# Narrow blocks moved between the last wide ones, one block of program for both stages, and tiles turned without TensorE

### Which function is being tuned?

```python
q_a, k_a, v_a, z_a, q_i, k_i, w_i, qkv_b, z_b, a_b, b_b = _split_proj(h @ w_in)
o_a = _dsa_attention(...)            # indexer, top-k mask, softmax attention, 2 kv heads
o_a = o_a * jax.nn.silu(z_a)
conv_out = jax.nn.silu(_causal_conv(qkv_b, conv_state, conv_w))   # q, k, v of 8 heads
# gated delta rule, in blocks of 64 tokens:
a_mat = jnp.where(strict, jnp.einsum('bnhid,bnhjd->bnhij', kb, k) * decay, 0.0)
sol = lax.linalg.triangular_solve(a_mat + eye, rhs, ...)
v_new = u_n - w_n @ s
o = qg_n @ s + qk_n @ v_new
s = s * jnp.exp(gl_n) + kd_n.T @ v_new
y = x + jnp.concatenate([o_a, rmsnorm(o_b) * jax.nn.silu(z_b)], axis=-1) @ w_out
```

### What was edited?

Three things are changed together.

The three early late blocks stand in the list of projection blocks, ahead of the value blocks of heads 5, 6 and 7, with their weights in the ring of the projection and their sums side by side in one bank. The two stages stand in one block of program with no barrier between them, and waits on single semaphores take its place.

Keys, values and the attention's values are turned by VectorE in squares of 32 x 32 during the projection, and stored tokens first into a second scratch, four stores of 32 partitions with runs of 32 numbers for each block and four small ones for the sample's tokens; the second stage loads them from there. Blocks of values are no longer stored features first. TensorE turns only the two tiles of queries of a head. GpSimd writes each 16 x 16 block of the inverse a second time with rows and columns swapped, and eight more small loads a head put these into U16, which the products read. Buffers, banks and the places of steps in a segment follow, and the output weights load into other buffers. The indentation of moved bodies is left out of this diff:

```diff
+    early = {H - EARLY_LATE + n: ("late", n, LATE_FROM[kind] + j * P) for n, (kind, j) in enumerate(LATE[:EARLY_LATE])}
     order = [("keys", 0, C_KI), ("kv", 0, C_K)]
     order += [("index", j, C_QI + j * P) for j in range(8)]
@@ -77,9 +80,10 @@
         order += [("conv", j, C_B + (H + j) * P), ("own_conv", j, C_B + j * P)]
     for j in range(H):
+        order += [early[j]] if j in early else []
         order += [("conv", H + j, C_B + (2 * H + j) * P)]
     return order
...
-LATE_BANKS = [7, 3, 5] + [(1, 7)[n % 2] for n in range(RAMP_LATE - EARLY_LATE)] + [7] * (len(LATE) - RAMP_LATE)
+LATE_BANKS = [7] * EARLY_LATE + [(3, 7)[n % 2] for n in range(RAMP_LATE - EARLY_LATE)] + [7] * (len(LATE) - RAMP_LATE)
...
-        with nc.Block() as block:
-            @block.sync
-            def _(sp):
+        def project_sync(sp):
...
                 sp.wait_ge(wide_steps, 6 * len(WIDE))
-                load_values(sp, scratch, R, v_loaded)
-                load_late(LATE_RAW)
+            sp.wait_ge(nat_stored, 16 * NAT_STORES * (H + 1))
+            sp.wait_ge(nat_cleared, 3)
+            load_natural_keys(sp, scratch, R, keys_nat_loaded, 0)
+            load_natural_values(sp, scratch, R, values_nat_loaded, 0)
+            sp.wait_ge(values_stored, 16 * NAT_STORES)
                 sp.dma_start(K["kT"], scratch["wide"][1:1 + KV, :, 0:TOK].rearrange("n p t -> p n t")).then_inc(attention_loaded, 16)
-                for m in range(LATE_RAW + 1, NCH * EARLY_LATE + LATE_RAW - 1):
-                    load_late(m)
+            for kv in range(KV):
+                sp.dma_start(K["vN"][:, :, kv, :], scratch["natural"][2 * H + kv, 0:NT, :, :].rearrange("n t f -> t n f")).then_inc(v_loaded, 16)
+                sp.dma_start(K["vS"][:, kv, :], scratch["natural"][2 * H + kv, NT, 0:DEC_T, :]).then_inc(v_loaded, 16)
...
+            pool.wait_ge(wide_steps, 6 * len(WIDE))
+            for place in (*R["natk"], R["natv"]):
+                pool.memset(place[:, NT, :], 0.0).then_inc(nat_cleared, 1)
...
+                if kind == "keys" or j < KV:
                     act.dma_start(scratch["wide"][w, :, 0:TOK], flat).then_inc(wide_stored, 16)
+                else:
+                    act.wait_ge(values_turned, j - KV + 1)
+                    store_natural(act, 2 * H + j - KV, ybuf, oy[0], values_stored)
...
+            def store_natural(act, n, of, tail, stored):
+
+                for b in range(P // BLOCK):
+                    rows = slice(b * BLOCK, (b + 1) * BLOCK)
+                    to = scratch["natural"][n, 0:NT, :, rows].rearrange("n (b t) f -> t (n b) f", t=BLOCK)
+                    act.dma_start(to, of[rows, 0:SEQ].rearrange("t (b f) -> t b f", f=BLOCK)).then_inc(stored, 16)
+                    act.dma_start(scratch["natural"][n, NT, 0:DEC_T, rows], tail[(b + 1) * BLOCK - DEC_T:(b + 1) * BLOCK, 0:BLOCK]).then_inc(stored, 16)
...
-                    act.wait_ge(convolved, w - FIRST_CONV + 1)
-                    nc.scalar.activation(ybuf[:, :], ybuf[:, :], ACT.Silu).then_inc(silued, 1)
+                j = w - FIRST_CONV
+                act.wait_ge(y_turned, j + 1)
+                for of in (ybuf[:, :],) * (j < H) + (ynat,):
+                    nc.scalar.activation(of, of, ACT.Silu).then_inc(silued, 1)
                     count[0] += 1
                     act.wait_ge(silued, count[0])
+                if j < H:
                     act.dma_start(scratch["wide"][w, :, :], ybuf[:, :]).then_inc(wide_stored, 16)
+                store_natural(act, j, ynat, ynat[:, SEQ:], nat_stored)
...
-                    if o < 2:
+                out = narrow_bank[o % 2][:, 0:width]
+                if kind == "late":
+                    pe.wait_ge(sums_out, 1)
+                    out = bank[LATE_BANKS[BLOCKS[s][1]]][:, BLOCKS[s][1] * OWN:(BLOCKS[s][1] + 1) * OWN]
+                elif o < 2:
...
-                pe.wait_ge(narrow_out, len(NARROW))
-                pe.wait_ge(sums_out, 1)
-                for n in range(EARLY_LATE):
-                    for c in range(NCH):
-                        late_chunk(pe, n, c, bank[LATE_BANKS[n]][:, 0:OWN], own, late_raw, late_loaded, late_steps_done)
...
+            def turn_values(n):
+
+                dve.wait_ge(evacuated, 3 * (1 + KV + n + 1))
+                if n:
+                    dve.wait_ge(values_stored, 16 * NAT_STORES * n)
+                V.transpose(ybuf[:, 0:SEQ], flat[:, 0:SEQ])
+                V.transpose(oy[0][:, 0:BLOCK], flat[:, TOK - BLOCK:TOK]).then_inc(values_turned, 1)
...
+                dve.wait_ge(convolved, j + 1)
+                dve.wait_ge(rel_done, len(units))
+                if j:
+                    dve.wait_ge(nat_stored, 16 * NAT_STORES * j)
+                V.transpose(ynat[:, 0:SEQ], ybuf[:, 0:SEQ])
+                V.transpose(ynat[:, SEQ:], ybuf[:, CONV_OUT - BLOCK:]).then_inc(y_turned, 1)
...
+def load_natural_keys(eng, scratch, R, loaded, h):
+
+    to = R["natk"][h % 2]
+    eng.dma_start(to[:, 0:NT, :], scratch["natural"][h, 0:NT, :, :].rearrange("n t f -> t n f")).then_inc(loaded.sem, 16)
+    eng.dma_start(to[0:DEC_T, NT, :], scratch["natural"][h, NT, 0:DEC_T, :]).then_inc(loaded.sem, 16)
...
+                    sp.dma_start(scratch["block_u"].rearrange("t b r c -> (t b) r c"), block_a[:, :, :]).then_inc(inverse_out.sem, 16)
+                    wait(sp, inverse_out, h, 32)
 
-                    wait_before(sp, t16_turned, h, 2)
                     wait_before(sp, t4_ready, h, 4)
                     wait_before(sp, step_done, h, len(SOLVES))
                     for b in range(DIAGS):
                         rows = slice(b * DIAG, (b + 1) * DIAG)
+                        sp.dma_start(U16[rows, :, rows], scratch["block_u"][0:NT, b, :, :].rearrange("t r c -> r t c")).then_inc(t16_loaded.sem, 16)
+                    for b in range(DIAGS):
+                        rows = slice(b * DIAG, (b + 1) * DIAG)
                         sp.dma_start(T16[rows, :, rows], scratch["block_t"][:, b, :, :].rearrange("t r c -> r t c")).then_inc(t16_loaded.sem, 16)
...
+                    wait(sp, kv_scaled, h, 2)
+                    if h == 0:
+                        sp.wait_ge(nat_stored, 16 * NAT_STORES * 2 * H)
+                    if h + 1 < H:
+                        load_natural_values(sp, scratch, R, values_nat_loaded, h + 1)
+                    if h + 2 < H:
+                        wait(sp, keys_nat_loaded, h + 1, 32)
+                        load_natural_keys(sp, scratch, R, keys_nat_loaded, h + 2)
...
+                project_gpsimd(pool)
...
+                    wait(pool, inverted, h, INVERSE_STEPS)
+                    pool.tensor_copy(block_a[:, :, :], block_t[:, :, :].rearrange("p r c -> p c r")).then_inc(inverted.sem, 1)
...
                 def natural(h, i):
-                    if i == 0:
-
-                        wait_before(act, kv_scaled, h, 2)
                         wait_before(act, inverse_norms, h, 2)
                     turned(act, "N_turn", h, i)
-                    if i == N_PAIRS - 1:
-                        for k in range(OWN_TILES):
-                            square_sum(h, 2 * i - 2 + k, quad(turn_bank("N_turn", h, i))[:, 2 + k, :], TILES + k)
-                        copy(nat[:, NT, :, :], quad(turn_bank("N_turn", h, i))[:, 0:2, :]).then_inc(out_of("N_turn", h, i), 1)
-                        return
-                    copy(nat[:, 2 * i:2 * i + 2, :, :].rearrange("p t n c -> p (t n) c"), quad(turn_bank("N_turn", h, i))).then_inc(out_of("N_turn", h, i), 1)
-                    if i:
-                        read_out(act, "N_turn", h, i - 1)
-                        for t in (2 * i - 2, 2 * i - 1):
-                            square_sum(h, t, nat[:, t, 0, :], t)
+                    of = quad(turn_bank("N_turn", h, i))
+                    square_sum(h, 0, of[:, 0, :], TILES)
+                    if h:
+                        wait(act, squares, h, 0)
+                    do(sq[:, 1, :], of[:, 1, :], ACT.Square, accum_out=ssq[:, 0, TILES + 1:TILES + 2]).then_inc(out_of("N_turn", h, i), 1)
...
                 def head_squares(h, _k):
-                    read_out(act, "N_turn", h, N_PAIRS - 2)
-                    read_out(act, "N_turn", h, N_PAIRS - 1)
-                    for n, t in enumerate((NT - 2, NT - 1, NT)):
-                        square_sum(h, SLOTS - 3 + n, nat[:, t, 0, :], t)
+                    wait(act, keys_nat_loaded, h, 32)
+                    read_out(act, "N_turn", h, 0)
+                    for t in range(TILES):
+                        square_sum(h, 1 + t, natk[h % 2][:, t, :], t)
...
-                def first(h, g):
-                    lo, hi = QUADS[g]
-                    wait(act, t16_turned, h, g + 1)
-                    if g == 0:
-                        wait_before(act, x6_done, h, 2)
-                    copy(TU[:, lo:hi, 1, :], quad(f_banks(h, "first")[g % 2])[:, 0:hi - lo, :]).then_inc(u_first.sem, 1)
...
                 def natural(h, i):
```

(175 more changed lines are left out.)

1033 lines of the change are left out of this document (473 added, 560 removed).

### What does the profiler show before the change?

One profiled execution on the slowest core, in us unless ns is written; L12 is line 12 of the kernel. 1 busy time (PEld: TensorE's weight loads), 2 busy tenths in 40 slices (PEclk: granted clock), 3 DMA queues, 4 the chain that ended last, 5 costly groups with the idle time before them and its releaser, 6 DMA issues. The chain is left out here.

```text
span 1126.0 us, 18862 instructions; the slowest of 8 cores (1103.8 to 1126.0 us)
## 1 busy us (share of the span) xinstructions
PE 1036.9 (92%) x7503; PEld 969.4 (86%) x7503; DVE 534.8 (47%) x988; ACT 311.8 (28%) x770; POOL 306.8 (27%) x445
## 2 busy tenths in 40 slices
PE   4987999999999999999999679899999997898996
PEld 4787767899999999999999568799898896688896
DVE  4740044325888888433443204335545555753323
ACT  5710133211111111112211025425425336331102
POOL 3510011121111221222222022661554554540001
PEclk9999999999999999999999869899999998999999
DMA  7538601423344444322123756554344412137831
GB/s 215 183 105 197 167 29 31 97 61 97 97 104 106 108 104 101 83 78 71 67 70 98 173 139 165 167 172 123 107 101 132 127 50 63 32 88 228 246 130 42
DMA packets 80316, 128.20 MB, mean 114 GB/s; under 512 B 28236, under 2 KB 34900, under 8 KB 80100
## 3 DMA queue, kind: packets, MB, share of 16 engines
q1 hardware_dynamic: 63444, 93.54, 30.4%
q10 hardware_dynamic: 16784, 33.46, 10.6%
HBM read 111.30 MB, written 15.66 MB: 113 GB/s over the span
## 5 line engine op out<-in xcount | busy, mean ns | idle before, releaser
L548 PE MATMUL big<-hH,wL 128*128 128x344 f32 (+1 forms) x960 | 312.3, 325 | 3.8 <-POOL wL L376 3.8
L550 PE MATMUL big<-hH,wH 128*128 128x344 f32 (+1 forms) x960 | 309.4, 322 | 0.0
L549 PE MATMUL big<-hL,wH 128*128 128x344 f32 (+1 forms) x960 | 308.4, 321 | 0.0
L548 PEld LDWEIGHTS big<-hH,wL 128*128 128x128 f32 x960 | 181.4, 189 | 8.7 <-POOL wL L376 4.9
L549 PEld LDWEIGHTS big<-hL,wH 128*128 128x128 f32 x960 | 181.5, 189 | 0.1
L550 PEld LDWEIGHTS big<-hH,wH 128*128 128x128 f32 x960 | 181.4, 189 | 0.0
L376 POOL TENSOR_TENSOR wL<-late_raw,wH 128x512 fp32r<-128x512 f32 x56 | 75.5, 1349 | 319.2 <-ACT wH L400 319.2
L913 PE MATMUL big<-own,late_raw 128*128 128x144 f32 x768 | 116.3, 300 | 24.6 <-DMA late_raw<-in_w_in 22.8
L913 PEld LDWEIGHTS big<-own,late_raw 128*128 128x128 f32 x768 | 105.6, 201 | 30.4 <-DMA late_raw<-in_w_in 24.3
L687 DVE TENSOR_TENSOR region<-big,inv_rms 128x344 f32<-128x344 f32 (+1 forms) x47 | 24.0, 518 | 178.5 <-PE big L550 164.4
L1401 ACT ACTIVATE window<-big 128x512 f32<-128x512 f32 (+3 forms) x125 | 59.7, 485 | 170.8 <-PE big L1634 46.9
(11 more groups left out here) (280 smaller groups left out, 1712.4 us busy)
## 6 DMA issues: line engine op xcount, KB each, us to landing
late_raw<-in_w_in SPq DMA_DIRECT2D x114, 256.0 KB, 4.7
late_raw<-in_w_in ACTq DMA_DIRECT2D x81, 256.0 KB, 3.4
region<-in_w_in SPq DMA_DIRECT2D x49, 256.0 KB, 4.6
window<-in_w_out SPq DMA_DIRECT2D x18, 512.0 KB, 8.0
wide_scratch<-region ACTq DMA_DIRECT2D x16, 521.5 KB, 5.7
region<-in_x_T SPq DMA_DIRECT2D x16, 520.0 KB, 5.3
window<-wide_scratch SPq DMA_DIRECT2D x10, 521.5 KB, 4.5
region<-in_w_out SPq DMA_DIRECT2D x10, 512.0 KB, 8.1
```

The costliest lines, as they stand in the source:

```text
L548: pe.matmul(o, wL[m % 2][:, k, :], hH[:, kk, a:b], start=first, stop=False)
L549: pe.matmul(o, wH[m % 2][:, k, :], hL[:, kk, a:b], start=False, stop=False)
L550: last = pe.matmul(o, wH[m % 2][:, k, :], hH[:, kk, a:b], start=False, stop=end)
```

### How fast was the old version?

| | |
|---|---|
| median of 3 runs | 1122.05 us (1121.62 to 1123.57) |
| profiled execution's own time | 1127.82 us, span 1126.0 us on core 7 |
| cores, spans | 1103.8 to 1126.0 us, mean granted clock 0.974 to 0.983 |
| TensorE busy | 1036.9 us, 92%, 7503 matmuls |
| VectorE, ScalarE, GpSimd busy | 534.8, 311.8, 306.8 us |
| DMA | 80316 packets, 128.20 MB, of them 28236 under 512 B |

### What happened to the run time?

The edit cost 1.3% of the run time.

The changed kernel takes 1135.38 us (median of 21 runs), the kernel before in the same job 1123.57 us: a ratio of 1.013 (95% interval 1.0109 to 1.0152), so about 15 us slower; the ratio leaves out the executions in which a die ran at a lower clock, the medians do not, and times below go by the ratio. The profiled execution has a span of 1131.9 us on core 3.

The account below looks back on a forecast made before the run. The prediction took TensorE to bound the kernel almost everywhere. About 52 us could go, 10 us were taken off that, and 1122 - 42 gave 1080 us, range 1055 to 1115, with chance 0.88 of faster.

Parts of the forecast that it names:

- the way to the slow side: Projection: a natural store taking 30 us holds VectorE about 7 us per value block; about 1150 us; chance of slower 0.09.
- 39.4 us of turns come off a stage in which TensorE is the limit.: TensorE's turns removed: 27.3 us for keys and values, 9.4 us for the inverse, 2.7 us for the attention's values.
- The inverse's 64 turns: Second stage: removing these turns from TensorE was to save 9.4 us.
- 144 turns of keys and values: Of 160 turns at line 1565, 0.19 us each, these were to leave TensorE, 27.3 us.
- Most of the 12.4 us idle between the stages can go.: 630 to 650 us: narrow blocks run between wide blocks with weights there early, so most of TensorE's 12.4 us idle goes.
- The 10 us that were taken off: Allowance for head 0's wait for natural tiles, the inverse's longer chain, and segments limited by VectorE or ScalarE.
- VectorE's turns fit: VectorE's 36 turns of 1,024 columns or less, some 20 us by estimate, fit its free time, 187 us in the projection.
- The moved narrow blocks found their weights in time: Three narrow blocks keep 96 matmuls, 14 us, but run between wide blocks where weights are there early.

### Why was the prediction wrong?

I forecast 1080 us, 42 us faster; it came out about 15 us slower. The main cause is a term that the sum did not have.

**ScalarE's time to issue the stores (the main cause).** The prediction priced the stores of turned tiles by when they land, and took VectorE's wait for a landed store as the way to the slow side. They land in 3.3 us, and TensorE lost its time elsewhere. 144 small stores are issued from ScalarE's program, in order with its work: 111 to 117 us in all by core, 5.0 to 9.0 us for a block of eight and 8.0 to 11.8 us for the last, at a cost that the prediction put at nothing. For the two attention value blocks the eight issues stood between two wide blocks, ahead of the split of the next block's weights, of which ScalarE makes the high and GpSimd then the low part. TensorE, which had had 2 us of idle time in 430 us there, stood idle for 12.2 us in three waits for these parts, and its granted clock was 0.95 over 130 us. With only those two blocks' stores moved to the third of the four chunks of weights of the next wide block, the kernel took 0.9973 of the kernel before in place of 1.013: 17.6 us, more than the whole loss. The other 128 stores stayed as they were, and the projection then ended at 642.0 us, about 1 us from what the kernel before and the moved narrow blocks add up to (629.1 and 11.6): in the projection it was the place of 16 issues, not the sum of 144.

**"39.4 us of turns come off a stage in which TensorE is the limit."** This term was too large, and that is the second step that failed. It took busy time over count, 0.19 us for a turn of keys and values and 0.15 us for the others. That busy time holds overlap with the next instructions and, for part of the turns, a low clock and waits. By the time from one start to the next the 226 turns were 28 us in the trace of the kernel before (median over the cores), and 25 us at the 0.11 us that a turn takes where nothing holds it up. TensorE's busy time fell by 24 us between the kernel before and the one with the two stores moved.
- The inverse's 64 turns: no gain that can be told. The longer way (a GpSimd copy, another store, eight more small loads a head) made TensorE wait 5.4 to 14.7 us by core for the inverse's loads; with the turns put back and the longer way taken out the kernel took 1.0116 of the kernel before, against 1.013, the difference known to some 5 us.
- Of the 144 turns of keys and values, 108 are for heads 2 to 7. With as many added again the kernel took 5 us more by the ratios (2 to 8), for 12 us of TensorE's time. Idle time in the stretch did not fall.
- The other 36 are for heads 0 and 1. Added again they cost 10 us, more than the 4 to 7 us that they could take: 5 us in the stretch where they stand, and the rest came with a lower granted clock in the heads behind, 0.94 in place of 0.97.

**"Most of the 12.4 us idle between the stages can go."** It did not. From the last wide matmul to head 1's products TensorE was idle for 25.8 us in place of 16.1. The waits for late weights did shrink, 13.3 to 6.1 us, but 13.1 us of waiting for head 0's matrix, which VectorE makes from a decay that ScalarE computes, and 3.5 us for the attention's keys came in their place (means over the cores). The narrow blocks had filled time in which head 0's chain runs, and ScalarE issues the last block's stores for 8.0 to 11.8 us ahead of head 0's decay. Where each value block went out in two long stores, issued in 1.0 us and landing the values in the wrong order, TensorE waited 5.9 us for head 0's matrix (mean over the cores) and was idle for 19.5 us. So some 6 of the 10 us more are the stores' issue; the rest is head 0's chain and the loads of keys and natural tiles (a DMA share of 0.82 to 1.04 there), which no run separates.

**The 10 us that were taken off for all this** were far too little: with the main cause taken away the change still gains only 0.27%, 3 us (1 to 5), of the forecast 42. Of the missing 39 the trace of that kernel shows 11 to 15 us in the price of the turns, 22 us between the stages (10 us more idle time in place of 12 less), and 5 us more idle time from head 7's products to the end, where TensorE waits 3.2 us for the last inverse's loads, which it had not done, and somewhat longer for output weights and VectorE; the forecast had no term for that. These sums are from single executions and add up only roughly.

**What held.** VectorE's turns fit: 1.25 us for 1,024 columns, 25 us in all where 20 had been estimated, and its busy time rose by 8 us. The moved narrow blocks found their weights in time: their place in the projection cost 10 to 13 us (it ended at 638.8 to 642.0 us in the three kernels with the two stores moved, against 629.1 us), about what their matmuls take.

The Trainium skill (Perfetto Trace Analysis, What "DMA-bound" means) counts the issuing engine's sequencer as a place of its own where a kernel can be DMA-bound, when its track is solid with DMA slices; these slices are the time to generate descriptors, not to move data. The trace agrees that this time is apart from landing, 5.0 to 6.2 us of slices for a block against 3.3 us to landing. ScalarE's track was not solid, with some 10% of the span in these slices; what cost time was where two groups of them stood. The Trainium skill (DMA: Bandwidth & Descriptors, Specifications) asks for pieces of at least 512 bytes for the full rate of a transfer. No run here tests that rate. Eight issues of such pieces held ScalarE for 3.0 to 3.9 us in place of 5.0 to 6.2, with a quarter of the number of pieces, so size and number are not told apart.

### What carries over to other kernels?

Price a DMA twice: when it lands, and for how long the engine that issues it is held; then ask what stands next in that engine's program. A store split in eight belongs behind work that others wait for, or, which was not tried here, on a queue that feeds nobody.

Price work on a pipelined engine by the time from its start to the start of what follows it, not by busy time over count: here 0.11 us against 0.15 to 0.19 for a turn, 12 us in a sum of 39. Putting idle work back is a cheap way to measure such a price, if the stretch, its idle time and its granted clock are read as well as the total. At the seam where this pipeline fills, TensorE's spare work covered head 0's chain, and moving it ahead opened a gap, with a granted clock of 0.50 in it.

### What was not expected of the hardware?

- How long an issue holds ScalarE depends on what was issued just before. The first of a group of eight, 1,024 pieces of 128 bytes, took 0.31 to 0.33 us in most value blocks; the same issue later in the group 0.4 to 1.5 us, 0.8 us as a median. A 2 KB store right behind it took 0.58 us and more, and 4.88 us once while the DMA share was near 1. An issue of 1,024 pieces of 512 bytes at the head of its group took 0.37 to 0.39 us.
- In a stretch in which TensorE worked for 1.84 of 10 us, most of it in one wait of 11.5 us, the granted clock was 0.50 (1.2 GHz). With turns added in heads 0 and 1, core 6 had a granted clock of 0.81 from 690 to 800 us with TensorE busy for 106.6 of these 110 us, while core 5 of the same die had 1.00 from 700 to 900 us: spans of 1127.8 and 1096.3 us for the same program. In the nine runs behind that kernel's ratio the lower clock came in pairs of neighbouring cores (0 and 1, 2 and 3 and so on), and which pairs changed from run to run.
